# Dilated pairs summed in the numerator's PSUM accumulation group instead of beside it

### Which function is being tuned?

```python
def dilated_attention_mixer(h, positions, w_in, q_norm_g, k_norm_g, w_out):
    ...
    for gi in range(B_GROUPS):
        o_g, lse_g = dilated_window_attention(q[:, :, gi], k[:, :, gi], v[:, :, gi],
                                              B_DILATIONS[gi], B_WINDOWS[gi] // B_DILATIONS[gi])
        outs.append(o_g)
        lses.append(lse_g)
    wts = jax.nn.softmax(jnp.stack(lses, axis=0), axis=0)
    o = jnp.sum(wts[..., None] * jnp.stack(outs, axis=0), axis=0).astype(h.dtype)
    o = o.reshape(Bn, S, B_W) * jax.nn.silu(z)
    return o @ w_out
```

### Which lines change?

Group 2's tiles are no longer multiplied into `ring`. Batches 3 and 4 are now multiplied in their own turn: of each tile, keys 0 to 63 and query columns 0 to 63, into the columns of `num[0]`. Query columns 64 to 127, with all 128 keys, are multiplied after the last batch into `num[1]`. So 16 matmuls of 64 columns stand where 8 of 128 stood. TensorE closes each half by a wait for its own last product and one increment of a new semaphore, `half_mm`. ScalarE's two copies of `num` into `fin` and VectorE's four additions are gone: VectorE multiplies `num` in PSUM with z. The first half's product with z moves from slot 36 to slot 28, its product with the gate and its store from 39 to 35; those of the second half stay in slot 38 and move from 40 to 39. TensorE's wait for `nzr` moves from the scores to the first batch of each half.

```diff
-NUMERATED = (BATCH0 + 2 * BATCHES + 2, BATCH0 + 2 * BATCHES + 4)
-NUMBERED = (28, BATCH0 + 2 * BATCHES + 1)
-FINISH = (39, 40)
+NUMERATED = (BATCH0 + 12, BATCH0 + 22)
+FINISH = (35, 39)
...
-                        if s in NUMBERED:
-                            half = NUMBERED.index(s)
-                            act.wait_ge(pv, m * PV + (pv_before[5 if half == 0 else BATCHES] + 1))
-                            act.wait_ge(o_stored, m * 32 + 16)
-                            act.activation(fin[:, half], num[half][:, :], ACT.Copy).then_inc(num_kept, 1)
...
-                    pe.wait_ge(num_kept, m * 2 + (half + 1))
+                    pe.wait_ge(nzr, m * 2 + (half + 1))
                 pe.wait_ge(p_kept[i % 2], kept_count(m, i) + 1)
                 for c, (g, tile, prev) in enumerate(batches[i]):
-                    mm = pe.matmul(num[half][:, out_cols(g, tile)], v[:, g, key_tile(g, tile, prev), :],
-                                   kept[:, i % 2, c, :], start=i in (0, 5) and c == 0,
-                                   stop=i in (2, 8) and c == 3, skip_group_check=True)
+                    if g == 2:
+
+                        a, keys = pairs_kept[0:64, tile, 0:64], slice(0, 64)
+                    else:
+                        a, keys = kept[:, i % 2, c, :], slice(0, P)
+                    cols = out_cols(g, tile)
+                    start = i in (0, 5) and c == 0
+                    stop = i == 4 and c == 3
+                    mm = pe.matmul(num[half][:, cols], v[keys, g, key_tile(g, tile, prev), :], a, start=start,
+                                   stop=stop, skip_group_check=True)
                 mm.then_inc(pv, 1)
+                if i == 4:
+                    pe.wait_ge(pv, m * (BATCHES + 1) + (5 + 1))
+                    pe.sem_inc(half_mm, 1)
 
             def multiply_pairs(m):
 
-                pe.wait_ge(p_kept[1], kept_count(m, 3) + 1)
-                pe.wait_ge(p_kept[0], kept_count(m, 8) + 1)
                 for j in range(T):
-                    mm = pe.matmul(ring[j // TH][:, j % TH * P:(j % TH + 1) * P], v[:, 2, j, :], pairs_kept[:, j, :],
-                                   start=True, stop=True)
+                    mm = pe.matmul(num[1][:, out_cols(2, j)], v[:, 2, j, :], pairs_kept[:, j, 64:P], start=False,
+                                   stop=(j == T - 1), skip_group_check=True)
                 mm.then_inc(pv, 1)
+                pe.wait_ge(pv, m * (BATCHES + 1) + (BATCHES + 1 + 1))
+                pe.sem_inc(half_mm, 1)
...
-                            pe.wait_ge(nzr, head * 6 + 6)
...
-                        if k == 0 and 0 <= i < BATCHES and batches[i][0][0] < 2:
+                        if k == 0 and 0 <= i < BATCHES:
                             multiply_batch(m, i)
...
                             half = NUMERATED.index(s)
-                            dve.wait_ge(num_kept, m * 2 + (half + 1 + 2))
-                            dve.wait_ge(pv, m * PV + PV + 1)
+                            dve.wait_ge(half_mm, m * 2 + (half + 1))
                             dve.wait_ge(o_stored, m * 32 + 16)
                             dve.wait_ge(evac, m * B_HALVES + B_HALVES)
-                            out = fin[:, half].rearrange("p (q j) -> p j q", j=T)
-                            for c in range(2):
-                                pairs = ring[c][:, :].rearrange("p (j q) -> p j q", j=TH)
-                                tiles = slice(c * TH, (c + 1) * TH)
-                                dve.tensor_tensor(out[:, tiles, :], pairs[:, :, half * 64:(half + 1) * 64],
-                                                  out[:, tiles, :], ALU.add).then_inc(nzr, 1)
-                            dve.wait_ge(nzr, m * 6 + (3 * half + 2 + 6))
-                            dve.tensor_tensor(fin[:, half], fin[:, half], z[:, half * HALF:(half + 1) * HALF],
+                            dve.tensor_tensor(fin[:, half], num[half][:, :], z[:, half * HALF:(half + 1) * HALF],
                                               ALU.mult).then_inc(nzr, 1)
```

More of the change, by code:

```diff
@@ L1304, in attention_heads @@
         pv = sem("pv")
-        num_kept, lden, larg, lexp, nzr, ogs = (sem(x) for x in ("num_kept", "lden", "larg", "lexp", "nzr", "ogs"))
+        half_mm, lden, larg, lexp, nzr, ogs = (sem(x) for x in ("half_mm", "lden", "larg", "lexp", "nzr", "ogs"))
         den_out, den_in, den_sum = sem("den_out"), sem("den_in"), sem("den_sum")
@@ L1362, in attention_heads @@
         assert len(batches) == BATCHES
-        pv_before = [sum(b[0][0] < 2 for b in batches[:i]) for i in range(BATCHES + 1)]
-        PV = pv_before[BATCHES] + 1
         def heads(eng, body):
@@ L1413, in keep_batch @@
             eng.wait_ge(p_turned, m * BATCHES + (i + 1))
-            eng.wait_ge(pv, m * PV + (pv_before[max(i - 1, 0)] + 1))
+            eng.wait_ge(pv, m * (BATCHES + 1) + max(i - 1, 0) + 1)
             n = len(batches[i])
@@ L1681, in _ @@
         def _(dve):
-            for s_, c in ((nsum, 1), (qkn, 2), (v_turned, 2), (ogs, 2), (pv, 1), (nzr, 6), (num_kept, 2), (larg, 1), (den_sum, 1), (p_kept[0], 1),
+            for s_, c in ((nsum, 1), (qkn, 2), (v_turned, 2), (ogs, 2), (pv, 1), (nzr, 2), (larg, 1), (den_sum, 1), (p_kept[0], 1),
                           (p_kept[1], 1), (o_stored, 16)):
@@ L1696, in body @@
                         if i == 0 and m is not None:
-                            dve.wait_ge(pv, m * PV + PV + 1)
+                            dve.wait_ge(pv, m * (BATCHES + 1) + (BATCHES + 1) + 1)
                             dve.wait_ge(mmax, m * 2 + 2)
@@ L1747, in body @@
                             dve.wait_ge(lexp, m + 1)
-                            dve.wait_ge(nzr, m * 6 + (3 * half + 3 + 6))
+                            dve.wait_ge(nzr, m * 2 + (half + 1 + 2))
                             dve.tensor_tensor(fin[:, half], fin[:, half], zl[:, half * HALF:(half + 1) * HALF],
```

### What did one profiled run look like?

How to read it: one execution, slowest core, us unless ns; L and a number is a source line. 1 busy time by engine, 2 the same in 40 slices (tenths; PEclk the granted TensorE clock), 3 DMA queues, 4 the chain that set the end, 5 groups by cost and what they waited for, 6 DMA issues and landing times. The chain is left out here.

```text
span 2456.9 us, 35479 instructions
## 1 busy us (share of the span) xinstructions
PE 2336.6 (95%) x11486; PEld 1941.4 (79%) x11486; DVE 1439.4 (59%) x2646; ACT 1263.6 (51%) x2564; POOL 232.5 (9%) x387
## 2 busy tenths in 40 slices
PE   6999999999999998799699999999999999999969
PEld 5778887887878786588688888888888888888757
DVE  4746666575757573676473655738284654738255
ACT  4546555565655554454554545455454545454433
POOL 1021221202020202640000000000000000000000
PEclk9999999999999998899899999999999999999979
DMA  3021222203021211688411211121121211121167
GB/s 114 28 62 49 52 53 59 74 27 84 27 72 29 71 40 33 216 278 264 178 35 36 61 40 47 33 60 35 41 63 35 60 35 47 39 56 38 18 230 267
DMA packets 280352, 189.41 MB, mean 77 GB/s; under 512 B 72173, under 2 KB 258693, under 8 KB 280229
## 3 DMA queue, kind: packets, MB, share of 16 engines
q1 hardware_dynamic: 280228, 187.88, 25.8%
HBM read 160.38 MB, written 27.46 MB: 76 GB/s over the span
## 5 line engine op out<-in xcount | busy, mean ns | idle before, releaser
L336 PE MATMUL b_proj<-g_h_hi,wb_w_hi 128*128 128x512 f32 x1280 | 510.7, 399 | 5.0 <-PEq L234 5.0
L336 PE MATMUL b_proj<-g_h_hi,wb_w_lo 128*128 128x512 f32 x1280 | 511.2, 399 | 0.0
L336 PE MATMUL b_proj<-g_h_lo,wb_w_hi 128*128 128x512 f32 x1280 | 510.2, 399 | 0.0
L336 PE MATMUL a_proj<-g_h_hi,wa_w_hi 128*128 128x512 f32 x784 | 324.2, 414 | 7.0 <-PEq L234 6.1
L336 PE MATMUL a_proj<-g_h_lo,wa_w_hi 128*128 128x512 f32 x784 | 323.4, 413 | 0.0
L336 PE MATMUL a_proj<-g_h_hi,wa_w_lo 128*128 128x512 f32 x784 | 317.4, 405 | 0.0
L336 PEld LDWEIGHTS b_proj<-g_h_hi,wb_w_hi 128*128 128x128 f32 x1280 | 241.4, 189 | 53.9 <-issue 5.2
L336 PEld LDWEIGHTS b_proj<-g_h_hi,wb_w_lo 128*128 128x128 f32 x1280 | 241.2, 188 | 50.0
L336 PEld LDWEIGHTS b_proj<-g_h_lo,wb_w_hi 128*128 128x128 f32 x1280 | 241.4, 189 | 49.2
L1536 ACT ACTIVATE b_acc<-b_proj,g_gains 128x512 f32<-128x512 f32 x96 | 66.1, 688 | 294.6 <-DVE b_qk L1792 208.2
L336 PEld LDWEIGHTS a_proj<-g_h_hi,wa_w_hi 128*128 128x128 f32 x784 | 149.0, 190 | 38.0 <-issue 8.7
(11 more groups left out here) (229 smaller groups left out, 4230.7 us busy)
## 6 DMA issues: line engine op xcount, KB each, us to landing
wb_raw<-in_b_w_in_dram SPq DMA_DIRECT2D x80, 512.0 KB, 3.9
p_w_raw<-in_a_w_out_dram SPq DMA_DIRECT2D x64, 512.0 KB, 3.9
wa_raw<-in_a_w_in_dram SPq DMA_DIRECT2D x48, 512.0 KB, 4.2
p_w_raw<-in_b_w_out_dram SPq DMA_DIRECT2D x32, 512.0 KB, 4.1
a_out<-a_og SPq DMA_DIRECT2D x64, 128.0 KB, 1.8
p_a_raw<-a_out SPq DMA_DIRECT2D x64, 128.0 KB, 4.8
a_zx<-inverse_tiles SPq DMA_DIRECT2D x16, 384.0 KB, 4.4
u_tiles<-a_u SPq DMA_DIRECT2D x8, 512.0 KB, 3.2
```

Source lines behind the costliest of these rows:

```text
L336: last = pe.matmul(out, w[:, k, :], a[:, k, ks], start=(n == 0), stop=(n == 23))
```

### How fast was the old version?

| | us |
|---|---|
| median of 3 runs (lowest to highest) | 2458.86 (2458.65 to 2460.0) |
| time of the profiled execution | 2458.65 |
| its span in the profile | 2456.9 |
| PE busy in the span | 2336.6 (95%) |
| PEld (weight loads) | 1941.4 (79%) |
| DVE | 1439.4 (59%) |
| ACT | 1263.6 (51%) |

### What did the forecast say?

TensorE was taken to bound the attention stage, busy 931.31 of 934.00 us. Terms: 6.0 + 4.9 - 3.0, about 8 us more, put at 7 for idle gaps: 2466 us, range 2458 to 2473.

### What happened to the run time?

The edit cost 0.79% of the run time.

| | before | after |
|---|---|---|
| median, us (runs) | 2459.14 (4) | 2478.14 (4) |
| lowest to highest | 2458.65 to 2460.0 | 2476.84 to 2479.12 |
| time of the profiled execution | 2458.65 | 2480.48 |
| its span | 2456.9 | 2478.7 |

The changed kernel takes 19.0 us more; the ratio is 1.0079, with a 95% interval of 1.0062 to 1.0095.

The account below looks back on a forecast made before the run.

Parts of the forecast that it names:

- 80 ns for a narrow record: Attention-stage pair products: 32 records of 80 ns take 2.56 us, 0.85 us more per head, 6.0 us over seven heads.
- the waits for its own product: Attention stage, twice per head: TensorE's wait empties it and stops the next weight load; 0.35 us each, 14 waits, 4.9 us.
- the shorter ending: Last head: 4.83 us of VectorE work behind TensorE becomes about 1.3 us; less added costs, about 3 us saved.
- work that falls into TensorE's idle gaps: Whole sum: some of the about 8 us added falls into TensorE's few idle gaps, so 7 us is forecast.
- The removed work of ScalarE and VectorE: Full attention stretch: two ScalarE copies and four VectorE additions removed per head cost nothing there, because both engines have slack.

Follow-up runs that it names:

- both side costs taken away: Changed kernel without TensorE's waits for its own last product and with batches 3 and 4 over all 128 keys; ratios 1.0008 and 1.0016 to the kernel before.

### Why the forecast had the direction right and the size wrong

The forecast was 7 us more, 2466 us with a range up to 2473 us; measured were 19.0 us more, 2478.14 us.

**Main cause: twice as many products, each at the old price.** The attention layer's projections keep TensorE busy nearly all the time at full clock, so work added there adds its time. For the pairs it now issues 16 products of 64 columns where it issued 8 of 128. 16 records of 128 columns took 1.71 us, 107 ns each; 16 of 64 columns, without a wait, take 1.70 us, 106 ns each. Splitting the products in the kernel before, with nothing else changed, cost 1.78 us a head by its trace and 12.5 us in time, with contiguous columns; so it is not the spread of the columns either. In the changed kernel, counted at full height, the added records are 0.84 us for each of two batches, 1.7 us a head and 11.8 us over the seven heads of the full stretch. The floor is the loading of the weights: with only 64 of v's 128 features loaded for the same 64 columns, a record fell to about 60 ns. The Trainium skill, in "TensorE: Matmul & The Clock Gate", section "LDWEIGHTS (loading the stationary operand)", states a load time in ns of the weight's columns divided by 1.2, whatever the number of rows. By it, an estimate, a load takes 107 ns for 128 columns and 53 ns for 64; the records of 106 and about 60 ns agree, and so do records over 64 rows, which start 112 ns apart like those over 128.

**The step that failed: 80 ns for a narrow record.** The forecast took a record of half the columns to cost between half and all of 107 ns, and put 80 ns, so 6.0 us for seven heads. The upper bound was the truth, and the term is 11.8 us. The one row that it was read from, of 128 columns, could not tell whether the columns or the weights set the 107 ns. Another place of the trace of before could: records of 64 columns with 128x128 weights in the first layer, at a granted clock of 1.00.

```profile
58.11 0.28 PE L718 MATMUL a_turn<-a_cols,g_tri 128*128 128x64 f32 x1
58.23 0.39 PE L719 MATMUL a_turn<-a_cols,g_ones 128*128 128x64 f32 x2
```

The last record of the first line and the two of the second, one behind the other, took 0.31 us to the start of the next projection at 58.42 us. That is 103 ns each, where half of 107 ns would have made 0.16 us of it.

**Overlooked: the 64-row tile costs extra.** The forecast priced the products that use 64 of 128 keys like the others. Their batch of 8 records took 1.04 us, over all 128 keys 0.84 us; entering it took 0.09 us more and the restart behind it 0.05 us more. That is 0.34 us a batch, 4.8 us for 14. From the second record on they start 112 ns apart at either height, so it is the price of going into the tile and out of it again. With all keys but the waits left in, the rows of the trace give 3.7 us, since part of this price in the first half's last batch hides behind the wait there. The Trainium skill, in "TensorEngine Tiling (Array Packing)", section "Key Properties", says that a change of the tiling mode drains TensorE. The two edges agree with it.

**Right: the waits for its own product.** The forecast gave 0.35 us to each wait of TensorE for its own last product. With VectorE waiting on that product instead, the first half's last batch fell from 1.38 to 1.03 us and the 16 records behind the last batch from 2.04 to 1.70 us: 0.34 us each, 4.8 us for 14, against 4.9 us forecast. That the size was met so closely is in part luck: it was read from a product 0.61 us behind the one before it instead of 0.23 us, and 0.21 us of that was idle time until VectorE had written an operand, which is another wait.

**Right in kind, too large: the shorter ending.** About 3 us were forecast to be saved in the last head. VectorE's work behind the last product did fall from 4.83 to 1.5 us, but from the last projection to the last store's issue the saving is 27.7 - 25.4 = 2.3 us, and 1.7 us to the end of the span. The first half's product with z now stands ahead of a copy of probabilities that TensorE waits for (that copy starts 0.62 us later behind the denominators), and the last 16 records took 3.51 us at a granted clock of 0.50, the 1.2 GHz level, against 2.90 us at a mean of 0.67. In the ending before, the clock fell while TensorE waited 7.6 us for such a copy; in the one after it fell behind two such waits, of 0.7 and 0.9 us.

**The sum.** 11.8 + 4.8 + 4.8 - 1.7 = 19.7 us, beside 19.0 us between the medians. Between the two traced executions, 21.8 us apart, two more terms belong to the stretch and nearly cancel. 1.2 us were added where the granted clock came up later at its start. 1.7 us were taken off at the products for which the kernel before waited for VectorE's sq_lo, the low half of the squares, and the changed kernel did not: the forecast had allowed 1 us for work that falls into TensorE's idle gaps. 2.6 us were added in the first layer; with all of them the sum is 21.8 us. The removed work of ScalarE and VectorE, 7 and 16 us, brought little by itself, as forecast.

**What the sum leaves out.** The terms don't simply add up against a slower execution of the kernel before. In another set of runs the kernel before took 2469.68 us and the changed one 2479.97 us, 10.3 us more. In a third set, a trace of the kernel before at 2466.99 us showed 3.4 us of waits for sq_lo instead of 0.5 us; the changed kernel showed none in two traces. With both side costs taken away the kernel was 0.08% (-0.02 to 0.18) and 0.16% (0.07 to 0.26) over the kernel before in these two sets, although its added records cost 11.7 us. In the third set the traces show why: 5.2 us of the 11.7 us were gained back at the products that wait for sq_lo in the kernel before. Where TensorE is slowed, VectorE is less late: in the other set, with VectorE's work the same, the changed kernel had no such wait and the quicker one without its side costs had 1.9 us. How late VectorE is differs between executions of one kernel, though (0 and 1.9 us without the side costs), and with the products split in the kernel before, where VectorE keeps its additions, 1.0 us of these waits stayed; how much the removed VectorE work does was not tested. Why the kernel before varies by 10 us from set to set stays open; its two traces, 8.4 us apart, differ by 3.6 us at sq_lo, 2.2 us in the first layer, 1.3 us in the clock at the start of the stretch and 1.3 us in the ending.

### What carries over to other kernels?

On an engine that is busy throughout, count instructions at their floor before counting columns: cutting an fp32 product in two doubles its price if the whole already costs no more than the loading of its weights. Look in the trace for a narrow record before estimating one. Rows that are multiplied by zeros can be free, and leaving them out can cost: here the change of tile and back cost 0.34 us for each batch of 8 records. Let the consumer wait on the increment of the last product, rather than the producer on itself.

### What did the runs show of the hardware that was not expected?

- An fp32 record with 128x128 weights cost 106 to 109 ns at 64 and at 128 moving columns; with 64 weight columns about 60 ns.
- A batch of 8 records over 64 rows took 0.34 us more than the same batch over 128 rows, all of it on going into the smaller tile and out again; from the second record on, records start 112 ns apart in both.
- A wait of TensorE for its own last product cost 0.34 us.
- At the start of the attention layer, after 5.0 us without work for TensorE, the granted clock stood at 0.50 for 2.9 to 5.7 us of the projections, which started 0.43 us apart instead of 0.23 us; the length differs between executions of one kernel.
- The kernel before ranged over medians of 2459 to 2470 us in four sets of runs, the changed kernel over 2478 to 2480 us in two.
